# Moving the S5 tables, the S5 products and the last group products to other places of the mixer stage of a hybrid decoder step, eight cores

## The chip, the cores and the metric

One Trainium2 chip, one program on its 8 cores, no exchange between them. The time is device microseconds (us) of the slowest core, the median over runs. A core has TensorE (PE; its weight loads PEld), VectorE (DVE), ScalarE (ACT), GpSimd (POOL) and SyncE (SP), each with its own instruction stream; they wait for each other through semaphores.

## The reference

One layer of a trunk is computed for 512 prompt rows and 8 sample rows. Each core owns 64 prompt rows and one sample row (65 rows, R) and recomputes from the input what it needs of the 448 rows before its own (columns 0 to 447 of `x_t`).

```
u = RMSNorm(h) @ W_in
m = concat[SSD(u_A) | S5(u_B) | ShortConv(u_C) | Pool(u_D)], each 512 wide, RMSNorm per group
h = h + m @ W_out
h = h + CrossAttn(RMSNorm(h), memory K/V)
h = h + relu(RMSNorm(h) @ W_up)^2 @ W_down
y = RMSNorm_final(h)
```

The S5 group is a diagonal complex recurrence. Its tables are exp(lam_re delta tau) times the cosine and sine of lam_im delta tau for 113 values of tau (tiles `e_re`, `e_im`, `cos_t`, `sin_t`, 128 x 1808 each); its output goes through gelu and a gated linear layer (glu).

## The kernel before, in words

All weights stream through a ring of 1 MB units in SBUF, asked for by SP in one fixed order; a unit's transfer waits until TensorE has used the unit that lay in its slot. Up to the own blocks four slots are in use, from the output projection on eight. A unit that needs more precision is split into a rounded high part (ACT, `hi_shared`, L707, and `hi_to`) and a low part (POOL at L608 for the shared part, DVE at L1799 for the rest), and the product is made of three matmuls.

The stages up to the output projection, each of them an order written out by hand:

- **u5 products** (L1136 on): 16 steps over the contraction, in eight pairs; a pair needs `x_h`, `x_l` (ACT `x_high`, L697, and DVE L1476) and the high and low half of a weight unit. Then the **dt products** (L1151), which wait until ACT has copied the first two of the eight result banks (`u5_ev` 2, L1152), and the row sums (`row_sums`, L988).
- **Tile blocks 0 to 5** (`tile_block`, L949, called at L1177 to L1184): 128 columns of W_in for all 528 columns of x (tile 1 for 80). Between steps stand small products, written as a dictionary from step to products: `turn_powers` (transposes of the S5 tables, L1014), `s5_state` (L1053), `turn_back`, `s5_inputs`, `decay_sums`. DVE takes each finished tile in `conv` (L1553); `s5_state(q)` waits until DVE's `state(q-1)` (L1609) has freed its two banks (`v_ev`).
- **Own blocks 0 to 4** (`own_block`, L970, called at L1185 to L1189): 512 columns for the own rows, four weight units each, with the remaining small products between steps. ACT takes each result in `take_own` (L798).
- Behind the last own block: the short convolution's product, the pool products, the group norms (`group_norms`, L843, and `group_scale`), two transposes (`turn_mix`), then **output parts 0 to 3** (`out_part`, L1244) of four units each. The first `h_add` of DVE and the first square of `rows_norm` (L867) stand in their engines' orders behind the splitting of the first units of the next projection.

DVE makes the S5 tables after its share of the u5 products: phases and range reduction from L1484 on, then `s5_ask`; ACT answers with two sines and, after two other pieces, an exponential (`s5_act` 2); DVE then multiplies the tables (`e_rdy`), on which `turn_powers` waits. POOL runs the low parts of the shared units with small loads between them.

Of the kernel before, what the change touches and what calls it, by code (L numbers as in the profile page):

```python
# [36 lines left out]
NT = 4  # L37
# [152 lines left out]
def build(nc, io, outs):  # L190
# [19 lines left out]
    with ctx:  # L210
# [475 lines left out]
        def _(act):  # L686
# [5 lines left out]
            def go(out, in_, func, sm, **kw):  # L692
                act.activation(out, in_, func, **kw).then_inc(sm, 1)  # L693
# [70 lines left out]
            hi_shared(13, 14)  # L764
# [41 lines left out]
            turned_powers(0, 8)  # L806
# [122 lines left out]
        def _(pe):  # L929
# [260 lines left out]
            pe.wait_ge(s.gwx_rdy, 3)  # L1190
            pe.wait_ge(s.own_ev, 4)
            for d in range(3):
                i = mm(ps[0:R, 1, :], cst[0:OB + 3, K_SH + R * d:K_SH + R * d + R], gwx[0:OB + 3, d, :], d == 0, d == 2)
            i.then_inc(s.sc_done, 1)

            pe.wait_ge(s.own_ev, 5)
            pe.wait_ge(s.pst_in, 16)
            pe.wait_ge(s.m_rdy, 1)
            for g in range(4):
                i = mm(ps[:, 2, R * g:R * g + R], po[0:OB + HIST, O_POOL + P * g:O_POOL + P * g + P],  # L1200
                       cst[0:OB + HIST, K_PM + R * g:K_PM + R * g + R], True, True)
            i.then_inc(s.pt_done, 1)
            pe.wait_ge(s.pt_ev, 1)
            pe.wait_ge(s.row_in, 64)
            pe.wait_ge(s.hl_rdy, 1)
            for g in range(4):
                i = mm(ps[0:R, 7, P * g:P * g + P], pool_t[:, g, :], poolw[:, g, :], True, True)
            i.then_inc(s.py_done, 1)

            def turn_mix(o):  # L1210
                pe.wait_ge(s.gsc_rdy, o + 1)
# [4 lines left out]
                i.then_inc(s.mixt_done, 1)  # L1216

# [73 lines left out]
            turn_mix(0)  # L1291
            turn_mix(1)
            pe.wait_ge(s.sc_ev, 1)
            out_part(0)
# [148 lines left out]
        def _(v):  # L1443
# [26 lines left out]
            v.wait_ge(s.gain_in, 16)  # L1470
            for i in range(KT // 2):
# [8 lines left out]
            tt(xsum[:, 0, :], xsum[:, 0, :], xsum[:, 1, :], ALU.add, s.xsum_rdy)  # L1480
# [4 lines left out]
            c = [s5c[:, i, :] for i in range(24)]  # L1485
            v.wait_ge(s.lam_in, 16)
            v.wait_ge(s.cst_in, 16)
            v.wait_ge(s.s5_act, 1)
            tt(c[1], lam[:, 0, :], c[0], ALU.mult)
            tt(c[2], lam[:, 1, :], c[0], ALU.mult)  # L1490
            taus = tau.unsqueeze(1).to_broadcast([P, NST, TAU])
            tt(cos_t[:], wide(c[2], TAU), taus, ALU.mult)
            ts(sin_t[:], cos_t[:], float(1 / (2 * np.pi)), ROUND, ALU.mult, ALU.add)
            ts(sin_t[:], sin_t[:], -ROUND, None, ALU.add)
            for x in (PI2_A, PI2_B, PI2_C):
                stt(cos_t[:], sin_t[:], -x, cos_t[:], ALU.mult, ALU.add)
            ts(sin_t[:], cos_t[:], PI_IN, -PI_IN, ALU.min, ALU.max)
# [6 lines left out]
            tt(e_t[0][:], wide(c[1], TAU), taus, ALU.mult, s.s5_ask)  # L1504
# [17 lines left out]
            v.wait_ge(s.s5_act, 2)  # L1522
            tt(cos_t[:], cos_t[:], cos_t[:], ALU.mult)
            ts(cos_t[:], cos_t[:], -2.0, 1.0, ALU.mult, ALU.add)
            cp(c[3], e_t[1][:, :, 1])
            tt(e_t[0][:], e_t[1][:], cos_t[:], ALU.mult)
            tt(e_t[1][:], e_t[1][:], sin_t[:], ALU.mult)
            for i, (x, n) in enumerate(((0, 1), (1, 1), (0, W), (1, W))):
                cp(c[4 + i], e_t[x][:, :, n], s.e_rdy if i == 3 else None)

            v.wait_ge(s.dt_exp, 2)
# [53 lines left out]
            lr, li = lam[:, 0, :], lam[:, 1, :]  # L1585
            tt(c[10], lr, lr, ALU.mult)
            tt(c[11], li, li, ALU.mult)
            tt(c[10], c[10], c[11], ALU.add)
            step(v.reciprocal(c[10], c[10]))
            ts(c[11], c[4], -1.0, None, ALU.add)  # L1590
            tt(c[8], c[11], lr, ALU.mult)
            tt(c[12], c[5], li, ALU.mult)
            tt(c[8], c[8], c[12], ALU.add)
            tt(c[8], c[8], c[10], ALU.mult)
            tt(c[9], c[5], lr, ALU.mult)
            tt(c[12], c[11], li, ALU.mult)
            tt(c[9], c[9], c[12], ALU.subtract)
            tt(c[9], c[9], c[10], ALU.mult)
            co, si = cos_t[:, :, 1:R], sin_t[:, :, 1:R]

            def rotation(out):

# [509 lines left out]
```

## Time and profile before

| | us |
|---|---|
| runs | 1107.02, 1028.1, 1026.03 |
| median | 1028.1 |
| profiled execution, its own time | 1025.72 |
| its span, slowest core (core 6) | 1023.9 |
| spans of the eight cores | 1010.8 to 1023.9 |

The profiled execution is compared with itself; 1.8 us lie around its span. Tables of stretches are cut where a stage ends: 61.76 is the first dt product, 70.30 the first product of tile 0; 92.89, 120.96, 147.34 are the moments at which SP's transfer that waits for the end of tile 1, 2, 3 is issued, 205.83 and 281.47 the same for own blocks 0 and 4, and 290.94 is the first product of output part 0.

### The profile page before, as it was taken

The page shows a single profiled execution, that of the slowest core. Times are in us where ns is not written, and L with a number is a line of the kernel's source. Part 1 is how long each engine was busy: PE and PEld are TensorE (multiplying, and loading weights), DVE is VectorE, ACT ScalarE, POOL GpSimd, SP SyncE. Part 2 cuts the span into 40 slices and gives each one's busy share as a digit, 9 for nine tenths or more (in the row PEclk, how much of TensorE's full clock was granted, in tenths as well). Part 3 has the DMA queues.
Part 4 walks back from the last instruction along what each step waited for, and adds up shares of the span by engine and source line. Part 5 has one row for each costly group of instructions (what it writes and reads, how often), then busy time and mean ns, then how long its engine had stood idle before and what let it go on. Part 6 is the DMA issues. An engine that isn't in the chain of part 4 may idle for free.

```text
span 1023.9 us, 11737 instructions; the slowest of 8 cores (1010.8 to 1023.9 us)
## 1 busy us (share of the span) xinstructions
PE 938.0 (92%) x4451; PEld 592.7 (58%) x4451; DVE 738.3 (72%) x943; ACT 524.0 (51%) x610; POOL 82.7 (8%) x67
## 2 busy tenths in 40 slices
PE   4999869889989899999997999999999999999996
PEld 4998869533433255577774555555555555555443
DVE  4976999864220399693487998887888796867776
ACT  6546311010120276573275777675776575757664
POOL 5434420102010000000000000000000000000000
PEclk9998979899999899998888999999999999999998
DMA  9523311699899999994199999999999999999993
GB/s 275 191 90 124 124 42 42 219 280 273 239 297 338 315 316 345 315 323 137 53 328 330 350 336 345 343 340 333 346 342 322 346 348 334 339 344 336 333 345 137
DMA packets 40512, 279.41 MB, mean 273 GB/s; under 512 B 5030, under 2 KB 5238, under 8 KB 7942
## 3 DMA queue, kind: packets, MB, share of 16 engines
q1 hardware_dynamic: 37752, 267.06, 77.7%
q0 software_dynamic: 2272, 10.79, 3.4%
q10 hardware_dynamic: 432, 0.81, 0.3%
q8 instruction: 36, 0.59, 0.2%
q14 instruction: 20, 0.16, 0.1%
HBM read 276.86 MB, written 1.77 MB: 272 GB/s over the span
## 4 chain that ended last, share of the span: by engine, by line
PE 61%; DVE 17%; DMA 15%; issue 3%; ACT 2%; POOL 0%; SPq 0%; DVEq 0%; ACTq 0%; POOLq 0%
PE ps L931 60%; DMA ring<-in_w 15%; DVE ring_l L1799 4%; DVE cvo L1456 2%; DVE T_v L1447 1%; DVE s5r L1619 1%; ACT hi_tail L693 1%; ACT nat L693 1%; DVE s5c L1447 1%; DVE raw L1447 1%; DVE cvo L1453 0%; DVE rt_im L1447 0%; PE ps L1274 0%; DVE e_im L1447 0%; DVE s5c L1459 0%
## 5 line engine op out<-in xcount | busy, mean ns | idle before, releaser
L693 ACT ACTIVATE hi_tail<-ring 128x1024 fp32r<-128x1024 f32 x384 | 394.1, 1056 | 241.3 <-DMA ring<-in_w 163.0
L1799 DVE TENSOR_TENSOR ring_l<-ring,hi_tail 128x1024 fp32r<-128x1024 f32 x384 | 450.6, 1220 | 89.2 <-ACT hi_tail L693 87.2
L931 PE MATMUL ps<-hi_tail,ta_h 128*65 128x512 f32 x320 | 127.6, 399 | 10.6 <-DVE ring_l L1799 10.6
L931 PE MATMUL ps<-hi_tail,ta_l 128*65 128x512 f32 x320 | 125.9, 393 | 0.0
L931 PE MATMUL ps<-ring_l,ta_h 128*65 128x512 f32 x320 | 125.8, 393 | 0.0
L931 PE MATMUL ps<-hi_tail,hid_h 128*65 128x512 f32 x256 | 102.0, 398 | 4.6 <-DVE ring_l L1799 4.3
L931 PE MATMUL ps<-hi_tail,hid_l 128*65 128x512 f32 x256 | 100.6, 393 | 0.0
L931 PE MATMUL ps<-ring_l,hid_h 128*65 128x512 f32 x256 | 100.5, 393 | 0.0
L931 PE MATMUL ps<-x_h,hi_in 128*128 128x264 f32 (+1 forms) x304 | 67.1, 299 | 13.2 <-POOL ring_l L608 13.2
L931 PE MATMUL ps<-ring,xo 128*80 128x512 f32 x160 | 72.1, 602 | 2.8 <-DMA ring<-in_w 2.8
L931 PEld LDWEIGHTS ps<-hi_tail,ta_h 128*65 128x65 f32 x320 | 43.4, 136 | 45.7 <-DVE ring_l L1799 17.1
L931 PE MATMUL ps<-x_l,hi_in 128*128 128x264 f32 (+1 forms) x304 | 65.0, 292 | 0.0
L931 PE MATMUL ps<-x_h,ring_l 128*128 128x264 f32 (+1 forms) x304 | 64.9, 292 | 0.0
L608 POOL TENSOR_TENSOR ring_l<-ring,hi_in 128x1024 fp32r<-128x1024 f32 x20 | 54.0, 2702 | 91.7 <-ACT hi_in L693 91.7
L931 PEld LDWEIGHTS ps<-hi_tail,ta_l 128*65 128x65 f32 x320 | 43.3, 135 | 30.7
L931 PE MATMUL ps<-ring,mix 128*65 128x512 f32 x128 | 59.7, 627 | 0.3 <-DVE mix L1447 0.3
L931 PEld LDWEIGHTS ps<-ring_l,ta_h 128*65 128x65 f32 x320 | 43.4, 136 | 27.7 <-issue 0.3
L931 PEld LDWEIGHTS ps<-x_h,hi_in 128*128 128x128 f32 x304 | 49.8, 198 | 13.2 <-POOL ring_l L608 13.2
L931 PEld LDWEIGHTS ps<-hi_tail,hid_h 128*65 128x65 f32 x256 | 34.6, 135 | 35.7 <-issue 12.5
L931 PEld LDWEIGHTS ps<-x_l,hi_in 128*128 128x128 f32 x304 | 50.0, 197 | 0.0
L931 PEld LDWEIGHTS ps<-x_h,ring_l 128*128 128x128 f32 x304 | 49.8, 197 | 0.0
L931 PEld LDWEIGHTS ps<-ring,xo 128*80 128x80 f32 x160 | 23.7, 153 | 44.6 <-issue 40.0
(346 smaller groups left out, 1147.9 us busy)
## 6 DMA issues: line engine op xcount, KB each, us to landing
ring<-in_w SPq DMA_DIRECT2D x237, 1024.0 KB, 15.5
x_t<-in_x_t SPq DMA_DIRECT2D x8, 528.0 KB, 14.8
ring<-in_mem_n SPq DMA_DIRECT2D x4, 1024.0 KB, 6.4
ring<-in_w_mem SPq DMA_DIRECT2D x4, 1024.0 KB, 17.3
mem_t<-in_mem_t POOLq DMA_DIRECT2D x1, 2048.0 KB, 24.9
ring<-in_cache_kt SPq DMA_DIRECT2D x2, 1024.0 KB, 9.3
ring<-in_cache_v SPq DMA_DIRECT2D x2, 1024.0 KB, 8.2
ring<-in_w SPq DMA_DIRECT2D x2, 512.0 KB, 9.6
```

Source lines behind the costliest of these rows:

```text
L608: pool.tensor_tensor(ring_l[i][:, w], ring[i][:, w], hi_in[g % HB_IN][:].bitcast(F32), ALU.subtract).then_inc(s.lo_p, 1)
L693: act.activation(out, in_, func, **kw).then_inc(sm, 1)
L931: return pe.matmul(bank_ap, lhsT, rhs, start=start, stop=stop, skip_group_check=share)
L1447: step(v.tensor_tensor(out, a, b, op), sm)
L1456: step(v.scalar_tensor_tensor(out=out, in0=a, scalar=sc, in1=b, op0=op0, op1=op1), sm)
L1619: step(v.tensor_reduce(s5r[:], T_v[:], AX.X, ALU.add))
L1799: v.tensor_tensor(ring_l[sl][:, w], ring[sl][:, w], hi_tail[i % HB_TAIL][:].bitcast(F32), ALU.subtract).then_inc(s.lo_v, 1)
```

## The change

- DVE makes the S5 phases inside the loop over the eight x pairs (one piece after each of pairs 2 to 6) and asks ACT right behind that loop; ACT loads `consts` earlier and makes both sines and the exponential between the splits of units 7 and 9, ahead of its copies of the u5 products. DVE multiplies the tables at once, and makes the S5 factors and the first rotation behind the dt sums instead of behind `conv(1)`.
- The S5 products stand one tile further forward; DVE's `state`, `conv`, `inputs` and `scan` are put in the matching order.
- `s5_outputs` goes from own block 3 to 2, `turn_gelu` and `glu` from 4 to 3; the short convolution's product and the first two `turn_mix` go into own block 4; the pool products go behind units 0 and 1 of output part 0, in bank 6 instead of 2. ACT's and DVE's orders follow.

```diff
             for i in range(5, 8):
                 x_high(i)
+                if i == 6:
+                    hi_shared(5, 6)
             act.wait_ge(s.dtf_in, 16)
             go(dt_w[:, :, 0:NH], dt_f[:], ACT.Copy, s.dtw_rdy)
-            hi_shared(5, 10)
+            hi_shared(6, 8)
+            act.wait_ge(s.s5_ask, 1)
+            step(act.activation(cos_t[:], sin_t[:], ACT.Sin, scale=0.5))
+            step(act.activation(sin_t[:], sin_t[:], ACT.Sin))
+            hi_shared(8, 9)
+            step.n[s.s5_act] = 1
+            step(act.activation(e_t[1][:], e_t[0][:], ACT.Exp), s.s5_act)
+            hi_shared(9, 10)
 
             act.wait_ge(s.xsum_rdy, 8)
...
-            act.wait_ge(s.s5_ask, 1)
-            step(act.activation(cos_t[:], sin_t[:], ACT.Sin, scale=0.5))
-            step(act.activation(sin_t[:], sin_t[:], ACT.Sin))
             squares(0)
             hi_shared(11, 12)
-            step.n[s.s5_act] = 1
-            step(act.activation(e_t[1][:], e_t[0][:], ACT.Exp), s.s5_act)
...
             group_norms(0)
+            take_own(4)
             act.wait_ge(s.rs_ask, 2)
...
-            tile_block(1, {})
-            tile_block(2, {2: [(turn_powers, g) for g in range(4)], 3: [(turn_powers, g) for g in range(4, 8)], 6: [(s5_state, 0)],
-                           10: [(decay_sums,)]})
-            tile_block(3, {2: [(turn_back, 0)], 6: [(s5_state, 1)]})
-            tile_block(4, {2: [(turn_back, 1)], 4: [(s5_state, 2)]})
-            tile_block(5, {0: [(s5_state, 3)], 6: [(turn_back, 2)], 12: [(s5_inputs, 0)]})
-            own_block(0, {0: [(s5_inputs, 1)], 4: [(s5_inputs, 2), (turn_back, 3)], 8: [(s5_inputs, 3)], 15: [(turn_back, 4)]})
+            tile_block(1, {4: [(turn_powers, 0), (turn_powers, 1)], 7: [(turn_powers, 2), (turn_powers, 3)],
+                           10: [(turn_powers, 4), (turn_powers, 5)], 13: [(turn_powers, 6), (turn_powers, 7)]})
+            tile_block(2, {1: [(s5_state, 0)], 6: [(decay_sums,)], 10: [(s5_state, 1)], 15: [(turn_back, 0)]})
+            tile_block(3, {6: [(s5_state, 2)], 12: [(turn_back, 1)]})
+            tile_block(4, {3: [(s5_state, 3)], 12: [(s5_inputs, 0)]})
+            tile_block(5, {1: [(s5_inputs, 1)], 4: [(turn_back, 2)], 8: [(s5_inputs, 2)], 13: [(s5_inputs, 3)]})
+            own_block(0, {3: [(turn_back, 3)], 14: [(turn_back, 4)]})
             own_block(1, {2: [(decay_rows,)], 8: [(past_states,)]})
-            own_block(2, {0: [(own_states,)]})
-            own_block(3, {2: [(own_rows,)], 10: [(s5_outputs,)]})
-            own_block(4, {6: [(turn_gelu,)], 14: [(glu,)]})
...
+            own_block(2, {0: [(own_states,)], 14: [(s5_outputs,)]})
+            own_block(3, {2: [(own_rows,)], 9: [(turn_gelu,)], 15: [(glu,)]})
...
+            own_block(4, {4: [(short_conv,)], 12: [(turn_mix, 0), (turn_mix, 1)]})
...
-            turn_mix(0)
-            turn_mix(1)
+            pe.wait_ge(s.own_ev, 5)
             pe.wait_ge(s.sc_ev, 1)
-            out_part(0)
+            out_part(0, lambda n: {0: pool_means, 1: pool_out}.get(n, lambda: None)())
...
                 if i:
                     tt(xsum[:], xsum[:], xsq[i % 2][:], ALU.add, s.xsum_rdy)
...
+                if i == 2:
+                    v.wait_ge(s.lam_in, 16)
+                    v.wait_ge(s.cst_in, 16)
+                    v.wait_ge(s.s5_act, 1)
+                    tt(c[1], lam[:, 0, :], c[0], ALU.mult)
+                    tt(c[2], lam[:, 1, :], c[0], ALU.mult)
+                    tt(cos_t[:], wide(c[2], TAU), taus, ALU.mult)
+                elif i == 3:
+                    ts(sin_t[:], cos_t[:], float(1 / (2 * np.pi)), ROUND, ALU.mult, ALU.add)
+                    ts(sin_t[:], sin_t[:], -ROUND, None, ALU.add)
+                elif i >= 4 and i < 7:
+                    stt(cos_t[:], sin_t[:], -(PI2_A, PI2_B, PI2_C)[i - 4], cos_t[:], ALU.mult, ALU.add)
+            ts(sin_t[:], cos_t[:], PI_IN, -PI_IN, ALU.min, ALU.max)
+            tt(e_t[0][:], wide(c[1], TAU), taus, ALU.mult, s.s5_ask)
...
-            rotation(0)
+            v.wait_ge(s.s5b_in, 32)
+            state(0)
             v.wait_ge(s.sums_done, 1)
...
             conv(2)
             state(1)
             v.wait_ge(s.sq_done, 2)
+            state(2)
             conv(3)
             turned_x(1)
-            state(2)
-            conv(4)
             state(3)
-            turned_x(2)
...
             inputs(0)
-            conv(5)
+            conv(4)
             inputs(1)
-            turned_x(3)
+            turned_x(2)
             inputs(2)
```

## Rows read from the trace of the kernel before

**Rows 1.** The page: the chain that ended last, by engine.
```profile
PE 61%; DVE 17%; DMA 15%; issue 3%; ACT 2%; POOL 0%; SPq 0%; DVEq 0%; ACTq 0%; POOLq 0%
```

**Rows 2.** By stretch: us; PE, PEld, DVE, ACT, POOL busy (x); PEclk, DMA share, GB/s.
```profile
70.30:92.89 22.59, 22.26 (x187) 21.88 (x187) 14.81 (x21) 19.73 (x23) 10.77 (x6) 0.99 0.26 95
92.89:120.96 28.07, 24.90 (x172) 23.83 (x173) 25.75 (x68) 10.08 (x17) 11.87 (x9) 0.83 0.30 113
120.96:147.34 26.38, 16.30 (x119) 15.90 (x118) 24.83 (x42) 5.31 (x11) 7.50 (x4) 0.81 0.11 41
...
147.34:205.83 58.49, 53.63 (x341) 42.99 (x340) 50.74 (x134) 5.49 (x12) 8.95 (x10) 0.94 0.41 140
205.83:281.47 75.64, 72.82 (x257) 28.86 (x256) 33.37 (x70) 7.19 (x9) 7.35 (x9) 1.00 0.90 262
281.47:290.94 9.47, 5.53 (x31) 3.32 (x29) 3.78 (x8) 7.34 (x15) 3.26 (x6) 0.96 0.89 239
```

**Rows 3.** TensorE in order of time, its longest wait: start, us; idle before in brackets.
```profile
136.11 1.22 PE L931 MATMUL ps<-u5p,e_n 112*128 112x128 f32 x4 [8.81 <-DVE s5v L1447]
```

**Rows 4.** VectorE in order of time, u5 stage.
```profile
16.45 3.47 DVE L1447 TENSOR_TENSOR xsum<-xsum,xsq 128x1056 f32<-128x1056 f32 x1
...
28.22 1.25 DVE L1447 TENSOR_TENSOR xsum<-xsum,xsq 128x1056 f32<-128x1056 f32 x1
...
64.49 1.10 DVE L1453 TENSOR_SCALAR sin_t<-cos_t 128x1808 f32<-128x1808 f32 x1
...
71.36 2.04 DVE L1447 TENSOR_TENSOR e_re<-s5c,cst 128x1808 f32<-128x1808 f32 x1
```

**Rows 5.** GpSimd in order of time: a low part meeting VectorE.
```profile
16.01 2.79 POOL L608 TENSOR_TENSOR ring_l<-ring,hi_in 128x1024 fp32r<-128x1024 f32 x1 [2.87 <-ACT hi_in L693]
```

**Rows 6.** ScalarE in order of time, 59 to 85 us.
```profile
59.81 2.82 ACT L693 ACTIVATE u5f<-ps 128x264 f32<-128x264 f32 x8 [2.57 <-PE ps L931]
62.65 1.28 ACT L742 ACT_TABLE_LOAD   x1
71.36 0.21 ACT L742 ACTIVATE rs<-rs 128x5 f32<-128x5 f32 x1 [7.43 <-DVE rs L1503]
...
74.51 1.72 ACT L748 ACTIVATE cos_t<-sin_t 128x1808 f32<-128x1808 f32 x1
...
80.32 1.06 ACT L693 ACTIVATE hi_in<-ring 128x1024 fp32r<-128x1024 f32 x1 [0.31 <-PE ps L931]
81.40 1.28 ACT L753 ACT_TABLE_LOAD   x1
82.69 1.72 ACT L753 ACTIVATE e_im<-e_re 128x1808 f32<-128x1808 f32 x1
```

**Rows 7.** Busy time by stretch, right behind TensorE's longest wait.
```profile
136.11:140.05 3.94, 3.94 (x18) 3.94 (x19) 3.56 (x12) 0.00 (x0) 0.00 (x0) 0.50 0.00 0
```

**Rows 8.** VectorE in order of time: a state, then a convolution.
```profile
130.27 0.69 DVE L1447 TENSOR_TENSOR T_v<-ps,bp_re 128x512 f32<-128x512 f32 x1
...
136.09 1.46 DVE L1447 TENSOR_TENSOR raw<-ps,rsb 128x264 f32<-128x264 f32 x5
...
142.18 0.69 DVE L1447 TENSOR_TENSOR T_v<-ps,bp_re 128x512 f32<-128x512 f32 x1 [0.17 <-DVE cvo L1456]
```

**Rows 9.** TensorE in order of time, behind own block 4.
```profile
281.27 2.74 PE L931 MATMUL ps<-gwx,cst 83*65 83x512 f32 x6
...
285.33 1.09 PE L931 MATMUL ps<-poolw,pool_t 128*65 128x128 f32 x8 [0.48 <-ACT pool_t L693]
289.83 0.47 PE L1215 MATMUL ps<-cst,m_ssd 65*128 65x65 f32 x4 [3.41 <-DVE m_ssd L1451]
```

**Rows 10.** Busy time by stretch, output parts.
```profile
281.60:307.20 25.60, 21.66 (x65) 8.49 (x64) 5.50 (x13) 7.42 (x16) 3.26 (x6) 0.93 0.97 298
307.20:332.80 25.60, 25.26 (x66) 8.45 (x65) 0.86 (x2) 0.00 (x0) 0.00 (x0) 1.00 1.00 338
```

**Rows 11.** The chain that ended last, in order of time: start, us, what.
```profile
327.88 14.85 DMA ring<-in_w
```

More of the change, by code:

```diff
@@ L1115, in s5_outputs @@
                 pe.wait_ge(s.hs_rdy, 1)
+                pe.wait_ge(s.dec_rdy, 1)
                 for j in range(NST):
@@ L1194, in _ @@
[L1194 to L1205, printed above, removed]
@@ new lines, in short_conv, with pool_means @@
+            def short_conv():
+                pe.wait_ge(s.gwx_rdy, 3)
+                pe.wait_ge(s.own_ev, 4)
+                for d in range(3):
+                    i = mm(ps[0:R, 1, :], cst[0:OB + 3, K_SH + R * d:K_SH + R * d + R], gwx[0:OB + 3, d, :], d == 0, d == 2)
+                i.then_inc(s.sc_done, 1)
+            def pool_means():
+                pe.wait_ge(s.own_ev, 5)
+                pe.wait_ge(s.pst_in, 16)
+                pe.wait_ge(s.glu_ask, 1)
+                for g in range(4):
+                    i = mm(ps[:, 6, R * g:R * g + R], po[0:OB + HIST, O_POOL + P * g:O_POOL + P * g + P],
+                           cst[0:OB + HIST, K_PM + R * g:K_PM + R * g + R], True, True)
+                i.then_inc(s.pt_done, 1)
@@ L1210, in turn_mix, with pool_out @@
+            def pool_out():
+                pe.wait_ge(s.pt_ev, 1)
+                pe.wait_ge(s.row_in, 64)
+                pe.wait_ge(s.hl_rdy, 1)
+                for g in range(4):
+                    i = mm(ps[0:R, 7, P * g:P * g + P], pool_t[:, g, :], poolw[:, g, :], True, True)
+                i.then_inc(s.py_done, 1)
             def turn_mix(o):
@@ L1470, in _ @@
             v.wait_ge(s.gain_in, 16)
+            c = [s5c[:, i, :] for i in range(24)]
+            taus = tau.unsqueeze(1).to_broadcast([P, NST, TAU])
             for i in range(KT // 2):
@@ L1483, in _ @@
             step.n[s.dtw_rdy] = 2
[L1485 to L1497, printed above, removed]
+            tt(xsum[:, 0, :], xsum[:, 0, :], xsum[:, 1, :], ALU.add, s.xsum_rdy)
+            v.wait_ge(s.s5_act, 2)
+            tt(cos_t[:], cos_t[:], cos_t[:], ALU.mult)
+            ts(cos_t[:], cos_t[:], -2.0, 1.0, ALU.mult, ALU.add)
+            cp(c[3], e_t[1][:, :, 1])
+            tt(e_t[0][:], e_t[1][:], cos_t[:], ALU.mult)
+            tt(e_t[1][:], e_t[1][:], sin_t[:], ALU.mult)
+            for i, (x, n) in enumerate(((0, 1), (1, 1), (0, W), (1, W))):
+                cp(c[4 + i], e_t[x][:, :, n], s.e_rdy if i == 3 else None)
             v.wait_ge(s.ssx_done, 1)
@@ L1520, in _, with rotation @@
             ts(e, e, -1.0, sm=s.dt_ask)
[L1522 to L1529, printed above, removed]
+            lr, li = lam[:, 0, :], lam[:, 1, :]
+            tt(c[10], lr, lr, ALU.mult)
+            tt(c[11], li, li, ALU.mult)
+            tt(c[10], c[10], c[11], ALU.add)
+            step(v.reciprocal(c[10], c[10]))
+            ts(c[11], c[4], -1.0, None, ALU.add)
+            tt(c[8], c[11], lr, ALU.mult)
+            tt(c[12], c[5], li, ALU.mult)
+            tt(c[8], c[8], c[12], ALU.add)
+            tt(c[8], c[8], c[10], ALU.mult)
+            tt(c[9], c[5], lr, ALU.mult)
+            tt(c[12], c[11], li, ALU.mult)
+            tt(c[9], c[9], c[12], ALU.subtract)
+            tt(c[9], c[9], c[10], ALU.mult)
+            co, si = cos_t[:, :, 1:R], sin_t[:, :, 1:R]
+            def rotation(out):
+                x, y, op = ((8, 9, ALU.add), (9, 8, ALU.subtract))[out]
+                tt(rt[out][:, :, 0:OWN], wide(c[x], OWN), co, ALU.mult)
+                tt(t_rt[:], wide(c[y], OWN), si, ALU.mult)
+                tt(rt[out][:, :, 0:OWN], rt[out][:, :, 0:OWN], t_rt[:], op)
+                cp(rt[out][:, :, OWN], c[x])
+            rotation(0)
             v.wait_ge(s.dt_exp, 2)
@@ L1583, in _ @@
             conv(1)
[L1585 to L1601, printed above, removed]
-                x, y, op = ((8, 9, ALU.add), (9, 8, ALU.subtract))[out]
-                tt(rt[out][:, :, 0:OWN], wide(c[x], OWN), co, ALU.mult)
-                tt(t_rt[:], wide(c[y], OWN), si, ALU.mult)
-                tt(rt[out][:, :, 0:OWN], rt[out][:, :, 0:OWN], t_rt[:], op)
-                cp(rt[out][:, :, OWN], c[x])
             def state(q):
@@ L1791, in mix_turned @@
                 tt(mix[:, w, :], turned(TB[o % 2], R), wide(gains[:, 1, w], R), ALU.mult, s.mixt_ev)
+            v.wait_ge(s.row5_in, 16)
+            tt(s5y[:], po[0:R, O_U5:O_U5 + GW], rows5[0:R, 0, :], ALU.mult)
+            diagonal(hl, 7, dex[:, 40:48], hz)
+            step(v.memset(smx[:], 0.0), s.hl_rdy)
+            v.wait_ge(s.y5_done, 1)
+            tt(s5y[:], s5y[:], ps[0:R, 4, :], ALU.add, s.y5_ask)
+            tt(heads(skip[:]), heads(xco[:, 0:GW]), wide(rsm[0:R, 16:24], HD), ALU.mult)
+            v.wait_ge(s.yo_done, 1)
+            tt(heads(m_ssd[:]), heads(ps[0:R, 3, :]), wide(dex[0:R, 32:40], HD), ALU.mult)
+            tt(m_ssd[0:OWN, :], m_ssd[0:OWN, :], ps[0:OWN, 2, :], ALU.add)
+            tt(m_ssd[:], m_ssd[:], skip[:], ALU.add)
+            v.wait_ge(s.z_rdy, 1)
+            tt(m_ssd[:], m_ssd[:], po[0:R, O_Z:O_Z + GW], ALU.mult, s.m_rdy)
+            v.wait_ge(s.ygt_done, 1)
+            cp(yg_t[:].rearrange("p a b -> p (a b)"), ps[:, 5, 0:4 * R], s.ygt_ev)
+            v.wait_ge(s.glu_done, 1)
+            tt(s5y[:], ps[0:R, 6, :], rows5[0:R, 1, :], ALU.add, s.glu_ask)
+            v.wait_ge(s.sig_rdy, 1)
+            tt(m_s5[:], m_s5[:], s5y[:], ALU.mult, s.m_rdy)
+            group_scale(0)
+            mix_turned(0)
+            mix_turned(1)
+            ts(rs[:, NT + 1:NT + 3], ss[:, NT + 1:NT + 3], 1.0 / D, EPS, ALU.mult, ALU.add)
+            step(v.reciprocal(rs[:, NT + 1:NT + 3], rs[:, NT + 1:NT + 3]), s.rs_ask)
+            v.wait_ge(s.sc_done, 1)
+            v.wait_ge(s.own_ev, 4)
+            tt(m_sc[:], ps[0:R, 1, :], po[0:R, O_GB:O_GB + GW], ALU.mult, s.sc_ev)
+            v.wait_ge(s.py_done, 1)
+            tt(m_pool[:], ps[0:R, 7, :], pool_row[0:R, :], ALU.mult, s.m_rdy)
             def lo_to(g):
```

59 lines of the change are left out of this document (11 added, 48 removed).

## The prediction

> **What bounds the kernel now.** Read the chain first: three fifths of the span lie on TensorE, 17% on VectorE, 15% on weight transfers [rows 1]. That is a mean over stages with different limits, so the second view is the busy time by stretch [rows 2]. The reader is to see three stages. From 70 to 92.9 TensorE is idle for 0.3 us of 22.6 and VectorE is busy for 14.8: TensorE sets the time. From 92.9 to 147.3 VectorE is busy for 50.6 us of 54.5 and TensorE idle for 13.3, at a granted clock of 0.83 and 0.81: VectorE sets it, and TensorE's longest wait, 8.81 us, is for its S5 states [rows 3]. In the own blocks TensorE is busy for 72.8 us of 75.6; behind them, from 281.5 to 290.9, it does 5.5 us of work in 9.5. From about 300 the transfers run at 338 GB/s with a DMA share of 1.00 [rows 10], and the chain lies 14.85 us on one weight unit [rows 11]. All later stages come after this one. So the change is worth what it moves the end of the own blocks (281.47) and the start of the output parts (290.94), as far as the weights can follow.
>
> **Part 1, the S5 phases inside the u5 stage: a loss.** Before, VectorE works without a pause from the sum at 16.45 to the end of the range reduction at 65.59 [rows 4], 49.1 us; that includes GpSimd's low parts, for a sum that meets one takes 3.47 us and ends 1.1 behind it, alone 1.25 [rows 4, 5]: a price of about 2.1 each, nine of them there. The changed loop has the same work up to the ask. It gains the exponent table (2.04 us [rows 4]), loses the last sum and the low part of dt's weights (0.9, now behind the ask), and escapes two low parts, since ScalarE now splits units' halves 8 and 9 only behind the sines (-4.2). The ask falls at 65.6 + 2.0 - 0.9 - 4.2 = 62.5.
>
> ScalarE then does, in order: two sines, 3.5 us with their gap; half 8, its table load and the exponential, 4.1 (80.32 to 84.41); half 9, 1.0; the first two of eight copies of u5 results, 0.7 (a quarter of 2.82) [rows 6]. That is 9.3 us: TensorE, whose dt products need these copies, starts them at 71.8. It starts them at 61.76 before. Its own u5 work slips by 2 at most (the x pairs come later, each by what VectorE puts between) and is then hidden in this stall of some 8 us. An earlier load of the constants (0.7 MB) and a later rounded half 5 cost nothing for the same reason; without the stall they would cost up to 3.
>
> A stall has an echo. Behind the 8.8 us wait TensorE's granted clock is 0.50 for the next 3.94 us of work [rows 7], which costs 2 us. I take the same here (bounds 0 and 4). So tile 0 starts at 70.3 + 10.1 + 2.0 = 82.4: **+12.1 us.**
>
> One more table load is needed, as the order of functions becomes sine, exponential, square root, exponential, where it was square root, sine, exponential. The row shows a load of 1.28 us right behind the copies, with the square root waiting 7.43 us after them [rows 6]: it is paid in idle time. The new load stands ahead of dt's exponentials, where VectorE has 9 us of S5 factors to do meanwhile, so I price it at 0. The Trainium skill, "ScalarE: Activation LUTs" (Table sets: the hidden batching unit), says the opposite of this order, all calls of a set together, and puts some 2.7 us on each switch. By it the sum would be 2.7 us higher; the trace shows the load at 81.40 and the exponential 1.29 us later [rows 6], and no more.
>
> **Part 2, tiles 0 to 2: a gain of 3.** Tile 0 to the end of tile 2 takes 50.7 us, 3.5 of them idle [rows 2]. The tables are ready before tile 0 now, so the idle time goes (-3.5); of the 28.1 us at clock 0.83, which lost at most 4.8, I take back half (-2.4); a second S5 state product (16 matmuls; four take 1.22 at half clock [rows 3], so 1.9) and a turn-back (five transposes, an estimate of 0.7 by the same rate) move in from tile 3, 2.6 us; ScalarE's copies of the turned tables pace tile 1 (+0.5). 50.7 - 3.5 - 2.4 + 2.6 + 0.5 = 47.9, so tile 2 ends at 82.4 + 47.9 = 130.3 (before 120.96).
>
> VectorE arrives at the same time, not earlier. Before, 51.7 us lie between the end of the exponential (84.41) and the third tile's convolution (136.09 [rows 8]). The exponential now ends at 70.1. The work that VectorE did in tile 0 ahead of it (14.8 us of stretch 2, less 8.4 behind 84.5, less the exponent table: 4.4) comes in between, and some 3 us of waiting for dt's sums, which TensorE makes 12 us later: 70.1 + 51.7 + 4.4 + 3 = 129.2.
>
> **Part 3, tile 3: the wait stays.** The third S5 product now stands at step 6 of tile 3 and needs the banks that VectorE's second state frees. That state stands behind the convolution of tile 2, which needs tile 2 complete. Convolution and state are 6.1 and 5.8 us [rows 8]: 11.9 behind the end of tile 2, while TensorE is at step 6 after 4.4 (6 of 16 steps of a tile that is its 16.3 us of work [rows 2] less 2.6 of small products and 2 for the clock). It waits 7.5 us, whoever was late before; behind it on its queue stand the rest of tile 3 and all later products. Tile 3 is then 16.3 + 7.5 = 23.8, against 26.4: **-2.6.** It ends at 154.1 (+6.7).
>
> **Part 4, tiles 4 and 5 and own block 0.** 58.5 us before, 53.6 of work [rows 2]. One state product and one turn-back have left (-2.6). The idle 4.9 stays about as long: the four input products are made as VectorE frees their banks (three short waits, 3.5 together as I count its steps of 5.8 and 6.1; bounds 0 and 6), and the small loads of GpSimd now meet a shorter own block 0 (1.5). **-2.6, with +0.4 for VectorE's lock: -2.2.** Own block 0 ends at 205.83 + 4.5 = 210.3.
>
> **Part 5, own blocks 1 to 4 and behind.** `s5_outputs`, gelu and glu only change block; what covers their operands is the fourteen steps of block 2 ahead of them, and if VectorE comes later than that, each us costs one (bounds 0 and 3). New in block 4 are the short convolution and two transposes: of the 5.5 us of work behind it, 2.74 and about 1 [rows 2, 9], 3.7 together. The blocks end at 281.47 + 4.5 + 3.7 = 289.7 (**+8.2**). Output part 0 can start 0.9 later, after ScalarE's copy of the last block (an estimate from the 0.35 of a copy half as wide [rows 6] and a handshake), at 290.6, a little before; the 3.41 wait for group norms [rows 9] goes. The two pool products, 2.1, now lie in it: TensorE is at +1.8.
>
> The weights are later. SP's order is unchanged: the units behind 33 stand behind a slot that own block 4 frees, so they are asked for 8.2 later, whatever semaphores came early. The chain then runs over the unit of rows 11, ahead of the first addition into h. But TensorE now frees slots right behind block 4, so the 298 GB/s of the first stretch can become the 338 of the next [rows 10]: 25.6 x (1 - 298/338) = 3.0 us back. The weights are at 8.2 - 3.0 = +5.2, the larger of the two.
>
> **Sum.** +12.1 - 2.8 - 2.6 - 2.2 + 3.7 - 3.0 = +5.2. The profiled execution took 1025.7, so 1030.9. The median of the runs shown is 2.4 above the profiled execution and the lowest 0.3 above; I stay at its own time: **1031 us.**
>
> **Rivals.**
> - *The ask comes in time.* If VectorE reached it by 52.5, ScalarE would be done by 61.8 and the 12.1 us of part 1 would not arise: 1031 - 12 = 1019, not slower. For it: the pieces are spread over a stretch in which only nine low parts disturb. Against: that wants five of seven low parts not to meet VectorE, which had no gap there in 49 us.
> - *The own stage starves.* Slower: own block 0 loses its input products and their waits, but has three slots, and GpSimd's small loads (3.7 MB by their shapes) keep their place. If its units land as late as the 14.85 of rows 11, three in flight give one unit in 5 us against 3.5 for TensorE, over seven units +10: 1041. It decides once a unit takes over 10.5 us to land. For it: a DMA share of 0.90 in the own blocks already [rows 2]; against: the mean rate there is 262 GB/s of 338.
> - *The weight stream hides it.* If the transfers after 290 set the end alone, the time stays at 1026. For it: 338 GB/s [rows 10]. Against: the stream starts when the own blocks free its slots.
>
> **Chances.** The forecast 0.58, the first rival 0.16, the second 0.14, the third 0.12. From 1016 to 1045 the range takes in both outer cases with 3 to 4 us for the clock's echo (0 to 4 per stall). The measurement tells some 2% (20 us) from no change. No case gets 2% faster (0.03); 2% slower needs starving and longer echoes together (0.08); within 2% 0.89.
>
> **What would show it.** Right: the dt products start near 72, behind ScalarE's copies; a wait of about 7 us for `s5v` in tile 3; own block 4 ends near 290 and output part 0 starts a microsecond later. Wrong: no wait ahead of dt; tile 2 ending before 122; own block 4 ending before 282 or after 297.

## The result and the profile after

The changed kernel is slower: ratio 1.025 to the kernel before on the same chip (95% interval 1.0174 to 1.0326; medians 1060.3 and 1027.4 us), and 1.0224 (1.0198 to 1.0249) on the chip of the last experiments. The medians are over all executions, the ratios and their intervals over the fast ones alone, since some executions of either kernel fall into a slower state at a lower granted clock. The forecast was 1031 us within 1016 to 1045: the side was right, the size was not. The profiled execution took 1057.93 us, its cores 1031.9 to 1056.0. The slowest, core 5, ran its own blocks at another clock (last section), so the stages are read on core 2, which did not.

Busy time by stretch, columns as in [rows 2], cut at the same kind of events: the first product of tile 0, then the transfers that wait for the ends of tiles 0 to 5 and of own block 0, and the end of own block 4.

```profile
81.80:98.80 17.00, 16.67 (x141) 16.29 (x140) 13.84 (x37) 8.69 (x14) 6.93 (x4) 1.00 0.20 64
98.80:113.40 14.60, 12.48 (x82) 12.16 (x81) 13.45 (x34) 8.94 (x13) 5.69 (x4) 0.73 0.24 72
113.40:136.10 22.70, 22.70 (x161) 22.70 (x162) 17.52 (x28) 6.38 (x13) 6.93 (x6) 0.80 0.47 139
136.10:163.90 27.80, 17.39 (x119) 16.98 (x119) 19.17 (x31) 4.88 (x7) 5.76 (x4) 0.75 0.11 39
163.90:186.00 22.10, 18.06 (x130) 17.88 (x129) 20.16 (x55) 3.00 (x5) 4.74 (x2) 0.85 0.14 48
186.00:204.10 18.10, 17.82 (x150) 17.56 (x149) 14.83 (x41) 1.11 (x3) 0.00 (x0) 1.00 0.17 59
204.10:227.50 23.40, 16.64 (x43) 6.20 (x42) 12.11 (x35) 1.28 (x5) 5.03 (x10) 0.85 0.93 273
227.50:303.50 76.00, 75.75 (x270) 29.90 (x268) 34.66 (x73) 11.91 (x17) 6.48 (x7) 1.00 0.74 249
```

The fourth line is tile 3: TensorE is idle for 10.4 us of 27.8, and its clock is 0.75. VectorE is now busy for only 19.2 of these 27.8 us, where it was busy for 24.8 of 26.4 [rows 2]: it no longer sets the time by its amount of work, yet TensorE waits for it. The seventh line is own block 0, with 6.8 us idle at a DMA share of 0.93. The waits of TensorE from 64 to 230 us name both:

```profile
PE ps L936 <- DVE s5v L1462: 14.0, 2, 10.0
PE ps L936 <- ACT u5f L693: 7.6, 1, 7.6
PE ps L936 <- DMA ring<-in_w: 6.8, 1, 6.8
PE ps L1027 <- ACT e_n L693: 2.1, 2, 1.1
```

The second line is the stall of part 1, ahead of the dt products. ScalarE in order of time shows it, against [rows 6]: the sines start when VectorE's exponent table is done, and the copies that the dt products need come behind all of it.

```profile
62.70 1.72 ACT L738 ACTIVATE cos_t<-sin_t 128x1808 f32<-128x1808 f32 x1 [12.53 <-DVE e_re L1462]
...
68.56 1.71 ACT L742 ACTIVATE e_im<-e_re 128x1808 f32<-128x1808 f32 x1
70.31 1.06 ACT L693 ACTIVATE hi_in<-ring 128x1024 fp32r<-128x1024 f32 x1
71.27 2.34 ACT L693 ACTIVATE u5f<-ps 128x264 f32<-128x264 f32 x8
```

The first line of the waits is tiles 3 and 4. VectorE in order of time, from its last piece ahead of tile 2's convolution on:

```profile
131.73 0.19 DVE L1462 TENSOR_TENSOR wdt<-dtm,dex 112x32 f32<-112x32 f32 x1
136.19 1.46 DVE L1462 TENSOR_TENSOR raw<-ps,rsb 128x264 f32<-128x264 f32 x5 [4.26 <-PE ps L936]
137.68 2.05 DVE L1474 COPY raw<-stc 128x3 f32<-128x3 f32 x1
...
144.58 0.69 DVE L1462 TENSOR_TENSOR T_v<-ps,bp_re 128x512 f32<-128x512 f32 x1 [0.15 <-DVE cvo L1471]
...
150.19 0.17 DVE L1462 TENSOR_TENSOR s5v<-s5r 128x16 f32<-128x16 f32 x1
```

and TensorE's third S5 product right behind:

```profile
150.42 3.78 PE L936 MATMUL ps<-u5p,e_n 112*128 112x128 f32 x16 [9.96 <-DVE s5v L1462]
```

VectorE sits idle for 4.26 us, waiting for the end of tile 2 before its convolution. The second S5 state stands behind that convolution (144.58 to 150.36), though its product was done in tile 2 (TensorE makes it from 129.04 to 131.12). So TensorE waits 10 us for a state of 5.8 us, of which VectorE could have made some three quarters in its own idle time. It made the first state 11 us earlier than before (at 118.97, 130.27 in [rows 8]) and ends the second at 150.36, 2.4 later than before (142.18 and some 5.8). The product that follows takes 3.78 us at half clock; the one in tile 4 takes 1.95.

Own block 0: the transfers asked for by SP and GpSimd from 195 to 232 us, median time to land.

```profile
ring<-in_w SPq DMA_DIRECT2D x5, 1024.0 KB, 13.5
wglu<-in_w_glu POOLq DMA_DIRECT2D x1, 1024.0 KB, 15.1
```

### The profile page after: what moved, and what is told of

It reads as the page before. It is cut to its first block, busy times and chain, and to the rows that moved or that the text cites. A ratio compares the mean times of both kernels' runs of the same rounds, so it can differ in the third digit from the quotient of the medians.

```text
span 1056.0 us, 11739 instructions; the slowest of 8 cores (1031.9 to 1056.0 us)
## 1 busy us (share of the span) xinstructions
PE 968.2 (92%) x4451; PEld 604.7 (57%) x4451; DVE 739.8 (70%) x943; ACT 524.4 (50%) x611; POOL 79.2 (8%) x67
## 4 chain that ended last, share of the span: by engine, by line
PE 65%; DVE 15%; DMA 13%; ACT 4%; issue 3%; SPq 0%; DVEq 0%; ACTq 0%
PE ps L936 64%; DMA ring<-in_w 12%; DVE ring_l L1818 4%; DVE x_l L1493 2%; DVE xsum L1462 1%; ACT hi_tail L693 1%; DMA x_t<-in_x_t 1%; ACT nat L693 1%; DVE cvo L1471 1%; DVE s5c L1462 1%; DVE cos_t L1471 1%; DVE T_v L1462 1%; DVE s5r L1636 0%; PE ps L1027 0%; PE ps L1290 0%
## 5 line engine op out<-in xcount | busy, mean ns | idle before, releaser
L936 PE MATMUL ps<-ring,xo 128*80 128x512 f32 x160 | 85.3, 692 | 4.4 <-DMA ring<-in_w 4.4
L936 PE MATMUL ps<-ring,mix 128*65 128x512 f32 x128 | 68.0, 697 | 1.1 <-ACT po L693 0.8
L936 PEld LDWEIGHTS ps<-x_h,hi_in 128*128 128x128 f32 x304 | 50.3, 199 | 16.1 <-POOL ring_l L608 15.1
L936 PEld LDWEIGHTS ps<-ring,xo 128*80 128x80 f32 x160 | 26.8, 172 | 54.3 <-issue 48.8
## 6 DMA issues: line engine op xcount, KB each, us to landing
ring<-in_w_mem SPq DMA_DIRECT2D x4, 1024.0 KB, 16.4
ring<-in_w SPq DMA_DIRECT2D x2, 512.0 KB, 10.1
```

What stands on the lines that cost most here:

```text
L936: return pe.matmul(bank_ap, lhsT, rhs, start=start, stop=stop, skip_group_check=share)
```

## The experiments

They ran on three chips (e1 to e4, e5 to e8, e9 to e12), and each ratio is against the kernel before on the same chip (its medians there: 1036.7 to 1038.9 us). Beside it stands the end of own block 4, worked out from each trace as the end of the last product with `xo` on a core, mean over its eight cores (six in e5, e11 and the first profile of the changed kernel, where two showed a clock of 0.81 in this part). Before: 281.2; changed: 303.0 in the first profile, 302.7 in e12.

| kernel | own block 4 ends | shift, us | ratio (95%) | ratio less 1, x 1037 us |
|---|---|---|---|---|
| e1 tables only | 282.9 | +1.7 | 1.002 (1.0004 to 1.0037) | 2.1 |
| e2 group products only | 285.6 | +4.4 | 1.0037 (1.0017 to 1.0058) | 3.8 |
| e3 changed, group products undone | 299.6 | +18.4 | 1.0171 (1.0141 to 1.0201) | 17.7 |
| e4 changed, sines behind the copies | 311.0 | +29.8 | 1.0281 (1.0257 to 1.0305) | 29.1 |
| e5 changed, S5 products undone | 286.3 | +5.1 | 1.0061 (1.0036 to 1.0087) | 6.3 |
| e6 changed, second state first | 292.9 | +11.7 | 1.0104 (1.0078 to 1.0129) | 10.8 |
| e7 changed, turned tables in tile 2 | 303.4 | +22.2 | 1.0197 (1.0173 to 1.0222) | 20.4 |
| e8 changed, small loads later | 298.3 | +17.1 | 1.0144 (1.0115 to 1.0173) | 14.9 |
| e9 changed, both states first | 297.2 | +16.0 | 1.0143 (1.0118 to 1.0169) | 14.8 |
| e10 e9, loads later, groups undone | 288.5 | +7.3 | 1.0055 (1.0033 to 1.0076) | 5.7 |
| e11 before, small loads later | 283.3 | +2.1 | 1.0003 (0.9986 to 1.002) | 0.3 |
| e12 changed, as it is | 302.7 | +21.5 | 1.0224 (1.0198 to 1.0249) | 23.2 |

In all twelve the last column follows the third within 2.2 us, over 0 to 30 us. Within that, what a part does to the time is what it does to the end of own block 4. So the parts can be weighed there.

**e1, the tables alone.** The edit is the first point of the change: both sines (`act.activation(... ACT.Sin ...)`) and the exponential ahead of the copies, the phases inside VectorE's loop, the factors behind the dt sums; all `tile_block` and `own_block` lines as before.

> The kernel before with part 1 of the change alone: S5 phases inside the loop over the x pairs, ScalarE's sines and exponential ahead of its copies of the u5 products, S5 factors behind the dt sums; S5 products, own blocks and pool products as before. Theory A (the stall of part 1 is carried to the end): dt products start near 72 and tile 0 near 82 (before 61.8 and 70.3), the wait of 8.8 us for S5 states in tile 3 shrinks to under 3, and some 8 of the 12 us are left: 1034 us, ratio 1.008. Rival (VectorE sets the tiles anyway, and its tables come 14 us earlier): tile 3 ends within 2 us of 147.3 and the time is 1026, ratio 1.000.

The rival held. The dt products start at 72.8 and tile 0 at 83.0 (means of the cores), 12 us late, and tile 3 ends at 146.0, where it ended at 148.1 before. Tile 2 to tile 3 takes 16.8 us instead of 27.5. VectorE sets this stage, and it is not late: on core 6 it begins its first state at 129.27, against 130.27 before [rows 8].

```profile
129.27 0.69 DVE L1451 TENSOR_TENSOR T_v<-ps,bp_re 128x512 f32<-128x512 f32 x1
```

So TensorE takes the stall out of what it would have waited later; its longest wait for a state is 3.1 us (waits of TensorE on core 6), where it was 8.81 [rows 3]:

```profile
PE ps L935 <- DVE s5v L1451: 6.2, 4, 3.1
```

**e2, the group products alone.**

```diff
-            own_block(3, {2: [(own_rows,)], 10: [(s5_outputs,)]})
-            own_block(4, {6: [(turn_gelu,)], 14: [(glu,)]})
+            own_block(3, {2: [(own_rows,)], 4: [(s5_outputs,)], 9: [(turn_gelu,)], 15: [(glu,)]})
...
+            own_block(4, {4: [(short_conv,)], 12: [(turn_mix, 0), (turn_mix, 1)]})
...
+            out_part(0, lambda n: {0: pool_means, 1: pool_out}.get(n, lambda: None)())
```

> The kernel before with part 5 alone: gelu and gated layer in own block 3, short convolution and two transposes in own block 4, pool products behind the first two units of output part 0; the S5 output product stands at step 4 of own block 3, since VectorE has its operands only at 241 us. Tables and S5 products as before. Theory A (the tail behind own block 4 was the price): own block 4 ends near 285 (before 281.5), output part 0 starts near 286 (before 290.9), and the 5 us reach the end: 1021 us, ratio 0.995. Rival (the weights behind own block 4 are asked for later and set the pace): output part 0 starts earlier too, but its units come no earlier, and the time is 1027 to 1030, ratio 1.000 to 1.004.

The rival held. Output part 0 starts at 286.4 instead of 290.8 (means), and the time goes up by 3.8 us. TensorE on core 6, in order of time, has the own block's last products, then output part 0 with the pool products in it; against [rows 9] the pause is gone:

```profile
281.08 3.61 PE L931 MATMUL ps<-ring,xo 128*80 128x512 f32 x8
285.46 3.65 PE L931 MATMUL ps<-ring,mix 128*65 128x512 f32 x8 [0.77 <-ACT po L693]
288.95 1.00 PE L931 MATMUL ps<-cst,po 95*128 95x65 f32 x8
```

The transfers asked for on this core from 260 to 345 us, first of before, then of e2, are as many; they take longer:

```profile
ring<-in_w SPq DMA_DIRECT2D x24, 1024.0 KB, 15.0
```

```profile
ring<-in_w SPq DMA_DIRECT2D x24, 1024.0 KB, 19.5
```

The units asked for at the end of own block 4 come 2.1 to 3.3 us later than before, those behind them up to 6.8 earlier, and all land 1.7 to 3.4 us later (worked out from issue and landing of each in both traces). The queues are full from there on (in e2 a DMA share of 0.98 from 285 to 307 us), so that asking earlier only lengthens the time to land.

**e3, the changed kernel without the group products.** The same lines as in e2 turned back, with the S5 output product at step 10 of own block 3, as before the change.

> The changed kernel with part 5 undone: own blocks 2 to 4, short convolution and pool products as before; tables and S5 products as changed. Theory A (the loss is made before the own blocks): own block 0 ends near 224 (before 205.8), output part 0 starts near 310, and the time is 1045 to 1050, ratio 1.02. Rival (the new own block 4 and output part 0 cost the most): own block 0 ends near 224 too, but the time falls to 1035 or lower, ratio 1.008.

Theory A: own block 0 ends at 225.6, output part 0 starts at 309.4, and the ratio is 1.0171. The loss is made by the end of own block 0; the group products add 3.1 us (302.7 to 299.6).

**e4, ScalarE's pieces behind its copies.**

```diff
-            act.wait_ge(s.s5_ask, 1)
-            step(act.activation(cos_t[:], sin_t[:], ACT.Sin, scale=0.5))
...
             for c in range(4):
...
                     go(u5f[:, c, XH * j:XH * j + XH], ps[:, 2 * c + j, 0:XH], ACT.Copy, s.u5_ev)
+            act.wait_ge(s.s5_ask, 1)
+            step(act.activation(cos_t[:], sin_t[:], ACT.Sin, scale=0.5))
...
             act.wait_ge(s.rs_ask, 1)
```

> The changed kernel with one move undone: ScalarE's two sines and the exponential stand behind its eight copies of the u5 products, all else as changed. Theory A (the stall ahead of the dt products is most of the loss): dt products start near 62, tile 0 near 71, every later mark is 10 to 12 us earlier than in the changed kernel, and the time is 1039, ratio 1.013. Rival (VectorE's tables pace tiles 1 to 3, and they now come 5 us later): tile 0 starts near 71, but tile 2 ends within 4 us of the changed kernel's 134, and the time is 1046 to 1050, ratio 1.02.

Neither held: the dt products still start at 70.9, tile 0 ends 8 us later than in the changed kernel, and the ratio is 1.0281. The waits of TensorE on core 2 show why:

```profile
PE ps L935 <- ACT rs L750: 10.1, 1, 10.1
...
PE ps L935 <- DVE x_l L1492: 5.0, 1, 5.0
```

Two other orders hold what ScalarE no longer holds. The edit also puts ScalarE's splits of halves 8 and 9 ahead again, so that two low parts of GpSimd meet VectorE, which the change had escaped. GpSimd and VectorE in order of time on core 2:

```profile
55.81 2.40 POOL L608 TENSOR_TENSOR ring_l<-ring,hi_in 128x1024 fp32r<-128x1024 f32 x1
```

```profile
55.91 4.21 DVE L1470 SCALAR_TENSOR_TENSOR cos_t<-sin_t,cos_t 128x1808 f32<-128x1808 f32 x1
```

In the changed kernel the same operation takes 2.04, at 54.76. The last x pair meets the second low part and comes later by both, TensorE waits 5.0 us for its `x_l` (0.9 at most in the changed kernel), and the u5 products themselves end at 71.9 on this core (64.5). And VectorE stands at the multiplication of the tables, waiting for the exponential, before it touches the row sums, for which tile 0 then waits 10.1 us. The stall of part 1 is in three orders at once; taking it out of one moves it.

**e5, the changed kernel without the S5 products one tile forward.** The lines `tile_block(1, ...)` to `own_block(0, ...)` and VectorE's and ScalarE's orders as before, `s5_outputs` at step 4 of own block 3.

> The changed kernel with the S5 products back in their old tiles (parts 2 to 4 undone), the orders of VectorE and ScalarE to match, and the S5 output product at step 4 of own block 3; tables and group products as changed. Theory B (the S5 products one tile forward make the loss; the time follows the end of own block 4 one to one): the end of own block 4 moves by what parts 1 and 5 moved it alone, 1.7 + 4.4 us over the mean of the cores, to 287, and the ratio is 1.006. Rival (the parts need each other: tables early and groups early cost without the products between): own block 4 ends beyond 295 and the ratio is 1.014 or more.

Theory B: 286.3 and 1.0061. Of the 21.5 us of the changed kernel 16.4 are the S5 products' new places.

**e6, the second state ahead of the convolution of tile 2.**

```diff
-            conv(2)
             state(1)
+            conv(2)
```

> The changed kernel with one swap on VectorE: the second S5 state stands ahead of the convolution of tile 2 instead of behind it. Theory B (the wait of TensorE in tile 3 is that order's: the third S5 product needs banks that the second state frees): the wait of 10 us in tile 3 goes, tile 2 to tile 3 takes 18 us instead of 27, own block 4 ends some 12 us earlier, near 291, and the ratio falls from 1.025 to 1.011. Rival (VectorE sets these tiles by its amount of work): the convolution of tile 2 slips by the state's 6 us, the wait moves to tile 4, own block 4 ends beyond 299 and the ratio is 1.018 or more.

Theory B. Two lines swapped give back 9.8 us. VectorE's pause is filled with the state, and the convolution starts at 137.95 instead of 136.19:

```profile
131.58 0.19 DVE L1462 TENSOR_TENSOR wdt<-dtm,dex 112x32 f32<-112x32 f32 x1
131.80 0.69 DVE L1462 TENSOR_TENSOR T_v<-ps,bp_re 128x512 f32<-128x512 f32 x1
...
137.95 1.07 DVE L1462 TENSOR_TENSOR raw<-ps,rsb 128x264 f32<-128x264 f32 x3
```

Tile 3 then takes 17.5 us (mean of the cores) instead of 27.3 in e12. On core 2 it is 18.6, with TensorE's clock at 0.91 instead of 0.75:

```profile
133.80:152.40 18.60, 15.83 (x119) 15.59 (x118) 17.04 (x29) 4.88 (x7) 5.75 (x4) 0.91 0.16 58
```

**e7, the turned tables back in tile 2.** `tile_block(1, {})`, two of the `turn_powers` at each of steps 0 to 3 of tile 2, `s5_state(0)` at step 4.

> The changed kernel with the eight turned S5 tables back in tile 2 (two at each of its steps 0 to 3, the first state at step 4), the rest as changed. Theory B (the short tile 1 can't hide ScalarE's copies, which cost 7 us there, and in tile 2 they would cost 3): tile 1 ends near 107 instead of 114, tile 2 near 131, own block 4 ends 3 us earlier, ratio 1.021. Rival (the copies cost the same wherever they stand): tile 2 ends at 134 and the ratio stays 1.025.

Inside the expectation's ratio, but not by its reason: tile 1 ends at 106.7 instead of 113.2, and tile 2 at 135.2, as in the changed kernel (134.9 in e12). The copies cost the same in either tile; own block 4 ends where it did. The rival held at the mark. The ratio's interval takes in the theory's 1.021 and not the rival's 1.025, but it overlaps that of the changed kernel in e12, so the ratio doesn't part the two.

**e8, the small loads later.**

```diff
+            pool.wait_ge(s.own_ev, 2)
+            load(wglu[:], io["w_glu"], s.row_in)
             pool.wait_ge(s.own_ev, 3)
+            load(poolw[:], io["pool_w"], s.row_in)
```

(the pool row with it; `h0z` alone stays, on a semaphore of its own).

> The changed kernel with three of GpSimd's small loads (gated layer's weights, pool weights, pool row) behind the results of own blocks 1 and 2 instead of ahead of own block 0. Theory C (they starve own block 0 of its weight units): units 13 to 15 land within 9 us of being asked for instead of 14, tile 5 to the end of own block 0 takes 20.5 us instead of 22 to 24, own block 4 ends 3 us earlier, ratio 1.021. Rival (the same bytes meet later own blocks): own block 0 is shorter, blocks 1 to 3 longer by as much, ratio 1.025.

Theory C, and over twice its size in own block 0: tile 5 to the end of own block 0 takes 15.1 us instead of 23.3 (e12), the units land in 8.1 us (median), and the wait for weights is nearly gone:

```profile
PE ps L938 <- DMA ring<-in_w: 0.6, 2, 0.3
```

Own block 0 ends 7.4 us earlier than in e12, own block 4 only 4.4: the later blocks give some back, so the rival held in part.

**e9, the fourth state first too.** Its product stands two steps earlier in tile 4.

```diff
-            tile_block(4, {3: [(s5_state, 3)], 12: [(s5_inputs, 0)]})
+            tile_block(4, {1: [(s5_state, 3)], 12: [(s5_inputs, 0)]})
...
+            state(1)
             conv(2)
-            state(1)
             v.wait_ge(s.sq_done, 2)
             state(2)
+            state(3)
             conv(3)
             turned_x(1)
-            state(3)
```

> The changed kernel with the second and the fourth S5 state each ahead of the convolution that stood before them on VectorE, and the fourth S5 product at step 1 of tile 4 instead of 3. Theory B (the second wait, 4 us in tile 4, is of the same kind: the first input product waits for the fourth state behind the convolution of tile 3): beyond what the first swap gave, tile 3 to tile 4 falls from 22.5 us to 17.5, own block 4 ends near 288 and the ratio is 1.0065. Rival (the convolution that is put off holds up its turn-back, and the wait moves there): tile 4 or tile 5 is longer by as much and the ratio stays at 1.010.

The rival held. Tile 3 to tile 4 falls from 22.5 to 15.9 us as theory B said, and tile 5 grows from 18.4 to 28.8. The wait is now for VectorE's first inputs:

```profile
PE ps L936 <- DVE hs_im L1462: 7.7, 1, 7.7
```

They stand behind the convolution that was put off and behind the carry over the tiles, a chain of small operations:

```profile
170.54 0.69 DVE L1462 TENSOR_TENSOR xcx<-ps,wdt 112x512 f32<-112x512 f32 x1
171.27 0.38 DVE L1474 COPY s5c<-s5v 128x16 f32<-128x16 f32 x2
...
176.74 0.43 DVE L1462 TENSOR_TENSOR w_re<-ps,rt_re 128x260 f32<-128x260 f32 x1
```

From 153 to 181 us VectorE pauses once, for 2.2. Here it is its amount of work that sets the time, and a swap can only move the wait.

**e10, the pieces together; e11, the loads in the kernel before; e12, the changed kernel beside them.**

> The changed kernel with the states ahead of the convolutions as in the run before, GpSimd's three small loads behind own blocks 1 and 2, and the group products of part 5 undone. If the parts add over the end of own block 4 (mean of the cores: 288 from the two swaps, less 4.7 for the loads, less 3.5 for the group products), it ends at 280, a microsecond ahead of the kernel before, and the ratio is 0.999. Rival (TensorE has no slack left once VectorE is out of the way, so the 11.8 us by which tile 0 starts late stay): own block 4 ends at 285 or later, ratio 1.004.

The rival's numbers held: 288.5 and 1.0055. Its reason is not shown by them: the second swap lost 4.3 us where 5 of gain were put in (292.9 to 297.2 in e9), and less 4.4 for the loads and 3.1 for the group products, the parts as measured add to 289.7.

> The kernel before with GpSimd's three small loads behind the results of own blocks 1 and 2, nothing of the change. Theory C: its own block 0, stretched by S5 input products, waits for weight units only 3 us, so the end of own block 4 gains 2 us and the ratio is 0.998. Rival (the bytes meet later own blocks instead): 1.000 or more.

The rival: 1.0003. Own block 0, long from S5 input products, takes 26.9 us with the loads and without them, and own block 1 takes 22.0 instead of 20.6 (mean of six cores). The starving belongs to the shorter block of the changed kernel.

> The changed kernel as it is, on the chip of these runs. Theory: the time follows the mean end of own block 4, 21.8 us later than before, ratio 1.021. Rival (the changed kernel has a further cost behind the own blocks, or the clock of 0.81 that its profile shows on two cores of one die from 227 us on belongs to it): ratio 1.025 or more, and the profile shows 0.81 in the own blocks again.

The theory: 1.0224, with no clock of 0.81 on any core. No version measured here is faster than the kernel before.

## Why the prediction was wrong

**Part 1 was right at its place.** The ask came at 62.7 (62.5 said), the dt products at 72.1 on core 2 (71.8), tile 0 at 81.8 (82.4). The u5 products slipped by 2.4 (mean), a little over the 2 allowed, and were hidden in the stall as said. The extra table load, ahead of dt's exponentials, stood in idle time, as priced: it takes 1.28 us from 92.84, the exponentials are done at 94.5, and VectorE turns to them at 97.6. The Trainium skill, "ScalarE: Activation LUTs" (Table sets: the hidden batching unit), puts some 2.7 us on a switch, and the forecast with that on top would have been 2.7 higher. The trace has a load of 1.28 and nothing that waits for it.

**Part 2, a gain of 2.8, was the first step to fail.** From the first product of tile 0 to the end of tile 2 the six cores took 53.4 us, not 47.9. Of the 3.5 us of idle time only 1.0 came back on core 2, for TensorE waits 2.1 us for ScalarE's copies of the turned tables (0.5 said). The clock of tiles 1 and 2 is 0.73 and 0.80, a loss of up to 8.5 us where 2.4 was left in the sum. The moved state product was worked out too low as well: four at 1.22 in half clock make 2.4 for sixteen at full clock, not 1.9, though the trace has 2.08. With the tables alone (e1) these three tiles take 46.2 us, where they took 49.7 before (means): the early tables are worth 3.5 there. It is the S5 products moved into them that take it back, 5.7 us (51.9 in e12) where 2.6 and the 0.5 for the copies were priced. VectorE was ready at 131.9 (129.2 said).

**Part 3, -2.6, had the right wait and too small a size.** The wait of 7.5 us was 10.0, the work 17.4 at a clock of 0.75 instead of 16.3, and tile 3 took 27.5 us (mean) against 23.8. Of the longer wait 1.9 is VectorE's copy of 2.05 us in the convolution (last section). What the step did not see lies beside its sum: it measured the change against the tile of the kernel before, which holds such a wait too. Once the tables come early that wait has no cause in VectorE's amount of work: e1 has the tile at 16.8 and e6 at 17.5. So the order of `conv(2)` and `state(1)` costs 9.8 us, and the 12 us of part 1, which e1 shows paid back by the end of tile 3 (146.0 against 148.1), stay lost.

**Part 4, -2.2.** From the end of tile 3 to that of own block 0 it took 63.4 us instead of the 56.2 of the forecast. The three short waits of 3.5 together are one of 4.0 in tile 4, at a clock of 0.85 over the tile, which takes 22.4 us instead of 14.0 (means). The small loads, priced at 1.5, made TensorE wait 6.8 us on core 2 and cost 8 us of own block 0 in e8, 4.4 of them to the end. The rival that starves the own stage had this mechanism and its point of decision (units took 13.5 us to land, over the 10.5). It stood there as a case of its own with a chance of 0.14, when nothing kept it from coming on top of the forecast.

**Part 5.** Own blocks 1 to 4 took 76.0 us, less than the 79.4 of the forecast; alone (e2) the group products cost 4.4 at the end of own block 4 (3.7 said), in the changed kernel 3.1 (e3). **The 3.0 us of weights given back never came**: in twelve kernels the time moved with that end, one to one, early output part or not. By the same table the third rival, a weight stream that hides the change, is out.

The misses, 5.5 + 3.7 + 7.2 - 3.4 = 13.0, put on the 8.2 forecast for the end of own block 4, make 21.2; measured 21.8. The rest of the distance is the 3.0 of the weights. By the runs, of 21.5 us: the order of the second state 9.8, the small loads 4.4, the group products 3.1, the tables 1.7; 2.5 are left to the rest of the S5 products' places, which no run took apart. The tables were added alone and the other parts each undone in the presence of the rest, so these shares can shift by what they share. Where the S5 products' places cost their 16.4 us is seen by setting e12 against e5, stage by stage: tiles 0 to 2 are 5.2 longer, tile 3 10.5, tile 4 5.2, and own block 0 is 3.6 shorter.

## What to carry to other kernels

Where a saturated stream of weights follows, weigh an edit by when it frees the last buffers that the stream waits for: work moved into the block that frees them costs its full length (4.4 us in e2), and an earlier start behind it is worth nothing. When a stage is sped up, do not measure a wait in it against the old stage, which contains it; ask which order keeps an idle engine from the work that its neighbour waits for. And a mechanism that can come on top of the forecast is a term of the sum, not a rival.

## What was not expected of the hardware

**A granted clock of 0.81 on two neighbouring cores.** The first profile of the changed kernel has it on cores 4 and 5 from 227 to 386 us, e5 on the same two from 234 to 392, the kernel before on cores 0 and 1 in pieces from 519 to 678, e11 on cores 0 and 1 in pieces up to 188 us and on cores 2 and 3 from 962; the other ten profiles have none, and the two other cores of the die are at 1.00 or 0.50 meanwhile. It is no property of the change: e12, the same kernel, has none. It costs where TensorE sets the time: own block 2 on core 5 and on core 2 of the same execution, busy time by stretch:

```profile
242.10:261.30 19.20, 19.20 (x41) 6.36 (x40) 12.06 (x19) 0.68 (x1) 0.00 (x0) 0.81 0.77 252
...
243.00:259.10 16.10, 16.10 (x41) 5.59 (x41) 10.06 (x16) 0.68 (x1) 0.00 (x0) 1.00 0.93 303
```

That is 1.19 times as long for the same 41 products. Core 5 ended 2.6 us behind core 7, the slowest of those at full clock, so the time of that execution owes it no more. The Trainium skill, "TensorE: Matmul & The Clock Gate" (Seeing it yourself, on the peak-current limiter), has the level, 13/16, and says that it takes the whole die; here two of four cores had it while the two beside them did not.

**A tiny operation of VectorE takes 2 us now and then.** The copy of 128x3 at 137.68, shown above, took 2.05 us and ended with a low part of GpSimd that was under way; a copy of the same shape in e9, at 181.00, with GpSimd idle, took 0.17. GpSimd in order of time, changed kernel:

```profile
137.31 2.40 POOL L608 TENSOR_TENSOR ring_l<-ring,hi_in 128x1024 fp32r<-128x1024 f32 x1 [6.91 <-ACT hi_in L693]
```

It is the price of [rows 4, 5] again, here on an operation of a fifth of a microsecond.
